# A top-2 mixture-of-experts block on one core: scores with tokens on the partitions, selection by comparing ranks, and row numbers of the first expert alone

**Profiler page.** The page is one execution under the profiler, slowest core; times in us unless marked ns, Lnnn a source line. Parts: engine busy times, 40 slices in busy tenths (PEclk is TensorE's granted clock), DMA queues, the critical chain, the costliest instruction groups (busy, mean ns, idle before and its releaser), DMA issues.

```text
span 585.9 us, 6140 instructions
## 1 busy us (share of the span) xinstructions
PE 489.2 (83%) x2123; PEld 354.5 (61%) x2123; DVE 410.2 (70%) x497; ACT 252.6 (43%) x341; POOL 128.5 (22%) x125
## 2 busy tenths in 40 slices
PE   0447999999899861689999999999999999999800
PEld 0345777777677641576766676667766776667300
DVE  0777579997797988577675657665776567665446
ACT  3534333232444460265464545555564546463102
POOL 3022445665444233100001000101010101000150
PEclk9957999999999995689999999999999999999965
DMA  8999523756937250658899999999999999945184
GB/s 274 411 391 393 206 106 144 287 190 242 400 142 271 118 214 2 252 184 318 311 355 365 397 371 367 397 401 378 373 380 410 379 371 367 375 163 180 51 316 171
DMA packets 47507, 167.36 MB, mean 286 GB/s; under 512 B 3552, under 2 KB 4096, under 8 KB 47488
## 3 DMA queue, kind: packets, MB, share of 16 engines
q1 hardware_dynamic: 39104, 143.15, 65.1%
q0 software_dynamic: 6384, 22.57, 10.0%
q10 hardware_dynamic: 2000, 1.38, 0.8%
HBM read 154.52 MB, written 12.58 MB: 285 GB/s over the span
## 4 chain that ended last, share of the span: by engine, by line
PE 73%; DVE 14%; DMA 3%; issue 3%; ACT 3%; POOL 2%; SPq 0%; POOLq 0%; DVEq 0%; ACTq 0%
PE bank L1280 31%; PE bank L1287 19%; PE bank L1192 11%; PE bank L1234 5%; DVE acc L709 4%; PE bank L1268 3%; DVE work L872 2%; DMA x_sb<-in_x_dram 2%; POOL low L390 2%; DVE low L803 1%; PE bank L1294 1%; PE bank L1217 1%; DMA ring<-y_rows,slot_main 1%; PE bank L1179 1%; DVE ring L1129 1%
## 5 line engine op out<-in xcount | busy, mean ns | idle before, releaser
L797 DVE TENSOR_TENSOR low<-ring,high 128x1024 fp32r<-128x1024 f32 x124 | 147.6, 1222 | 34.2 <-ACT high L575 26.4
L575 ACT ACTIVATE high<-ring 128x1024 fp32r<-128x1024 f32 x128 | 130.4, 1059 | 31.2 <-PE bank L1280 31.2
L1287 PE MATMUL bank<-ring,work 128*128 128x512 f32 x256 | 112.6, 593 | 1.0 <-DVE acc L1010 1.0
L1280 PE MATMUL bank<-high 128*128 128x512 f32 x256 | 81.7, 401 | 3.8 <-DVE low L797 2.2
L1287 PEld LDWEIGHTS bank<-ring,work 128*128 128x128 f32 x256 | 47.5, 190 | 54.9 <-issue 53.6
L1280 PE MATMUL bank<-low,high 128*128 128x512 f32 x256 | 80.6, 396 | 0.0
L1280 PE MATMUL bank<-high,low 128*128 128x512 f32 x256 | 80.4, 396 | 0.0
L709 DVE SCALAR_TENSOR_TENSOR acc<-ring,c_act,acc 128x1024 f32<-128x1024 f32 x48 | 73.9, 1540 | 4.0
L390 POOL TENSOR_TENSOR low<-ring,high 128x512 fp32r<-128x512 f32 x32 | 49.5, 1547 | 49.5 <-ACT high L498 49.5
L1192 PE MATMUL bank<-high 128*128 128x512 f32 x128 | 54.5, 426 | 4.3 <-DVE low L732 2.8
L1280 PEld LDWEIGHTS bank<-high 128*128 128x128 f32 x256 | 47.8, 192 | 13.5 <-issue 4.3
(11 more groups left out here) (166 smaller groups left out, 588.3 us busy)
## 6 DMA issues: line engine op xcount, KB each, us to landing
ring<-in_w_gate_up_dram SPq DMA_DIRECT2D x32, 2048.0 KB, 14.0
ring<-in_w_down_dram SPq DMA_DIRECT2D x16, 2048.0 KB, 10.6
ring<-in_w_ada_dram SPq DMA_DIRECT2D x8, 2048.0 KB, 10.8
ring<-in_w_ada_dram SPq DMA_DIRECT2D x8, 1024.0 KB, 18.1
ring<-in_w_in_dram SPq DMA_DIRECT2D x8, 1024.0 KB, 15.1
y_rows<-acc POOLq DMA_DIRECT2D x15, 512.0 KB, 8.5
ring<-in_w_out_dram SPq DMA_DIRECT2D x2, 2048.0 KB, 7.7
x_sb<-in_x_dram SPq DMA_DIRECT2D x4, 512.0 KB, 9.6
```

The source lines that it names most:

```text
L575: nc.scalar.activation(wchunk[0][:, k % 4], ring_k[slots[k // 4]][:, k % 4, :], ACT.Copy).then_inc(gu_high, 1)
L797: V.tensor_tensor(wchunk[1][:, k % 4], ring_k[slots[k // 4]][:, k % 4, :], as_f32(wchunk[0][:, k % 4]), ALU.subtract).then_inc(gu_low, 1)
L1280: last = mm(bank[h][:], xselT[a][:, k, :], wchunk[w][:, k % 4, h * F:(h + 1) * F], start=k == 0 and q == 0, stop=k == KD - 1 and q == 2)
L1287: last = mm(bank[2 + h][:], hidT[:, k, :], ring_k[slot][:, k, h * HALF:(h + 1) * HALF], start=k == 0, stop=k == KF - 1)
```

**Old kernel.**

| what | before |
|---|---|
| time, median of 3 runs | 587.85 us (587.0 to 588.67) |
| profiled execution: its span | 585.9 us |
| PE busy, of the span | 489.2 us (83%) |
| DVE busy | 410.2 us (70%) |
| ACT busy | 252.6 us (43%) |
| POOL busy | 128.5 us (22%) |
| share of the chain that ended last | PE 73%, DVE 14%, DMA 3%, issue 3%, ACT 3%, POOL 2% |

**Reference program.**

```python
c_act = silu(c); mod = c_act @ w_ada + b_ada          # six rows of D: sh1 sc1 g1 sh2 sc2 g2
x  = x + g1 * (mix(modulate(rmsnorm(x, norm1_g), sh1, sc1)) @ w_out)
h2 = modulate(rmsnorm(x, norm2_g), sh2, sc2)
s   = sigmoid(h2 @ w_router)                           # (512, 16)
sel = s + router_bias
gscore = top_k(sel.reshape(..., 4, 4), 2)[0].sum(-1)   # the two best of each group, summed
best   = argmax(gscore)                                # one group a token
idx    = top_k(where(in_group(best), sel, -inf), 2)    # its two best experts
w = s[idx] / sum(s[idx])
out = sum over e of combine[:, e] * ((silu(h2 @ Wg[e]) * (h2 @ Wu[e])) @ w_down[e])
x = rmsnorm(x + g2 * out, final_g)
```

**Change tried.**

- The logits of a token tile are computed with h2's transpose as the stationary operand, so that tokens lie on the partitions and 16 experts in the columns. One sigmoid of 128x64 writes the scores; the transposes of the scores and the copy behind them go. A one-element sigmoid is issued ahead of it.
- The selection compares each value with the four of its group (128x256 elements for the experts, 128x64 for the groups), counts those that are greater, or equal and earlier, and keeps ranks below 2 (experts) and below 1 (groups).
- POOL's four subtractions of 128x1024 (low parts of expert 0's first four chunks) go to DVE: two before `weights`, two after the first gathered tokens are split.
- The first batch of row numbers holds one expert, the second one, the third two. The second gather waits for the second batch. A third batch is read, and a fourth compared, before the first expert.
- `weights` uses the mask of 128x64.
- The last three `ada` operations (two of them after h2 before) go to the output projection, between its residuals.

```diff
@@ -217,7 +217,7 @@
 
         block = ctx.enter_context(nc.Block())
         LOOP = 3
-        BATCHES = [(0, 2), (2, 4), (4, 8), (8, 12), (12, E)]
+        BATCHES = [(0, 1), (1, 2), (2, 4), (4, 8), (8, 12), (12, E)]
@@ -365,14 +365,17 @@
                 to, pattern=pattern, base=base, channel_multiplier=step, allow_small_or_imprecise_dtypes=True)
             iota(icnt[:], [[1, PAD]], 1, 0).then_inc(pads_ok, 1)
             nc.gpsimd.memset(before[:], 1.0).then_inc(pool_order, 1)
-            pool.wait_ge(pool_order, 2)
+            nc.gpsimd.memset(earlier[:], 1.0).then_inc(pool_order, 1)
+            pool.wait_ge(pool_order, 3)
+            nc.gpsimd.affine_select(out=earlier[:], in_=earlier[:], compare_op=ALU.is_gt, fill=0.0, base=0,
+                                    pattern=[[1, GRP], [-1, GRP]], channel_multiplier=0).then_inc(const_ok, 1)
 
@@ -398,10 +401,6 @@
                 pool.wait_ge(h2_ok, 2 * t + 2)
                 pool.dma_start(h2_dram[t * P:(t + 1) * P, :], h2[t]).then_inc(h2_stored[t], 16)
 
-            for k in range(4):
-                pool.wait_ge(gu_high, k + 1)
-                nc.gpsimd.tensor_tensor(wchunk[1][:, k], ring_k[4][:, k, :], as_f32(wchunk[0][:, k]),
-                                        ALU.subtract).then_inc(gu_low, 1)
             for t in range(NT):
@@ -414,7 +413,7 @@
                 pool.dma_start(y_dram[e * P:(e + 1) * P, :], y_sb[e % 2]).then_inc(stored[e % 2], 16)
 
             for e in range(2):
-                pool.wait_ge(idx_ok, 1)
+                pool.wait_ge(idx_ok, e + 1)
                 gather(idx_main[:, e:e + 1], xg[e], gathered[e])
             for e in range(E):
@@ -598,13 +597,11 @@
                     act.wait_ge(ms2_ok, t)
                     lo = t if t > 1 else 0
                     nc.scalar.activation(stat[:, 1, lo:t + 1], stat[:, 3, lo:t + 1], ACT.Sqrt).then_inc(root2_ok, 1)
+            nc.scalar.activation(root_warm[:], ones[:, 0:1], ACT.Sigmoid)
             for t in range(2, NT):
                 h2T_copy(t)
-                if t == 3:
-                    act.wait_ge(logit_pe, NT)
-
-                cols = slice((t - 2) * 2 * P, (t - 1) * 2 * P)
-                nc.scalar.activation(scoreT[:, cols], bank[4 + t][0:E, cols], ACT.Sigmoid).then_inc(score_ok, 1)
+            act.wait_ge(logit_pe, NT)
@@ -847,8 +844,9 @@
             split_out_low(1)
             residual(0, NT - 1)
             residual(1, 0)
-            ada_next(1)
+            ada_next(2)
             residual(1, 1)
+            ada_next(len(todo))
             norm2_mean(0, 2)
             norm2_root(1, 0, 2)
             norm2_rows(0, 0)
@@ -865,76 +863,53 @@
             norm2_root(3, 3, 4)
             norm2_rows(3, 0)
             norm2_rows(3, 1)
-            ada_next(len(todo))
...
+            TG, N1 = NT * EG, NT * E
+
+            def four(i, n=4):
+                return work[:, i * N1:(i + n) * N1]
+
+            def pairs(ap, of):
+                lead = ap.rearrange("p (a i) -> p a i", i=of)
+                n = lead.shape[1]
+                return lead.unsqueeze(2).to_broadcast([P, n, of, of]), lead.unsqueeze(3).to_broadcast([P, n, of, of])
+
+            def ranks(values, n, to, more, tie):
+
+                other, own = pairs(values, GRP)
+                shape = lambda ap: ap.rearrange("p (a i j) -> p a i j", i=GRP, j=GRP)
+                first = earlier[:].rearrange("p (i j) -> p i j", i=GRP).unsqueeze(1).to_broadcast([P, n, GRP, GRP])
+                tt(shape(more), other, own, ALU.is_gt)
+                tt(shape(tie), other, own, ALU.is_equal)
+                tt(shape(tie), shape(tie), first, ALU.mult)
+                tt(more, more, tie, ALU.add)
+                link(V.tensor_reduce(to, more.rearrange("p (a j) -> p a j", j=GRP), AX_X, ALU.add))
+
+            te = lambda ap: ap.rearrange("p (t e) -> p t e", t=NT)
+            tge = lambda ap: ap.rearrange("p (a i) -> p a i", i=GRP)
 
             dve.wait_ge(bias_in, 16)
-            dve.wait_ge(const_ok, 9)
+            dve.wait_ge(const_ok, 10)
             for t in (1, 2):
                 dve.wait_ge(h2_stored[t], 16)
-            dve.wait_ge(score_pe, 1)
-            link(V.tensor_copy(s, bank[6][:, 0:NT * E]))
...
+            dve.wait_ge(score_ok, 1)
+            s, sel = route[0], four(8, 1)
+            tt(te(sel), te(s), bias_bc[:].unsqueeze(1).to_broadcast([P, NT, E]), ALU.add)
+            two, kept = four(9, 1), four(10, 1)
+            ranks(sel, TG, two, four(0), four(4))
+            link(V.tensor_scalar(two, two, 2.0, None, ALU.is_lt))
+            tt(kept, two, sel, ALU.mult)
+            score, place_g = four(11, 1)[:, 0:TG], four(11, 1)[:, TG:2 * TG]
+            link(V.tensor_reduce(score, tge(kept), AX_X, ALU.add))
+            ranks(score, NT, place_g, four(0, 1), four(4, 1))
+            link(V.tensor_scalar(place_g, place_g, 1.0, None, ALU.is_lt))
+            mask = route[14][:, 0:N1 // 2].bitcast(BF16)
+            in_best = place_g.unsqueeze(2).to_broadcast([P, TG, GRP])
+            V.tensor_tensor(tge(mask), tge(two), in_best, ALU.mult).then_inc(mask_ok, 1)
@@ -944,10 +919,12 @@
 
             def token_numbers(b):
 
-                for e in range(*BATCHES[b], 2):
-                    q = place.rearrange("p (t e) -> p t e", t=NT)[:, :, e:e + 2]
-                    ins = V.tensor_tensor(onehot[:, :, e:e + 2, :], q.unsqueeze(3).to_broadcast([P, NT, 2, P]),
-                                          iota_1[:].unsqueeze(1).unsqueeze(1).to_broadcast([P, NT, 2, P]), ALU.is_equal)
+                first, end = BATCHES[b]
+                for e in range(first, end, 2):
+                    n = min(2, end - e)
+                    q = place.rearrange("p (t e) -> p t e", t=NT)[:, :, e:e + n]
+                    ins = V.tensor_tensor(onehot[:, :, e:e + n, :], q.unsqueeze(3).to_broadcast([P, NT, n, P]),
+                                          iota_1[:].unsqueeze(1).unsqueeze(1).to_broadcast([P, NT, n, P]), ALU.is_equal)
                 ins.then_inc(hot_ok, 1)
 
...
-                link(V.tensor_reduce(combine[:, 0, :], low, AX_X, ALU.add))
-                link(V.tensor_reduce(combine[:, 1, :], high, AX_X, ALU.add))
-                tt(tile4(5), combine[:, 0, :], combine[:, 1, :], ALU.add)
-                link(V.reciprocal(tile4(5), tile4(5)))
-                tt(combine[:, :, :], combine[:, :, :], tile4(5).unsqueeze(1).to_broadcast([P, 2, NT]), ALU.mult)
+                own, lead = four(0, 1), four(1, 1)[:, 0:NT]
+                wide = lead.unsqueeze(2).to_broadcast([P, NT, E])
+                tt(te(own), te(mask), desc[:].unsqueeze(1).to_broadcast([P, NT, E]), ALU.mult)
+                link(V.tensor_reduce(lead, te(own), AX_X, ALU.max))
+                tt(te(m_low), te(own), wide, ALU.is_equal)
+                tt(m_high, mask, m_low, ALU.subtract)
+                for i, m in enumerate((m_low, m_high)):
+                    tt(own, m, s, ALU.mult)
+                    link(V.tensor_reduce(combine[:, i, :], te(own), AX_X, ALU.add))
+                tt(lead, combine[:, 0, :], combine[:, 1, :], ALU.add)
+                link(V.reciprocal(lead, lead))
+                tt(combine[:, :, :], combine[:, :, :], lead.unsqueeze(1).to_broadcast([P, 2, NT]), ALU.mult)
 
             m_low, m_high = route[12], route[13]
             token_numbers(0)
@@ -981,9 +953,12 @@
             V.tensor_copy(counts, bank[7][:, NT * E:(NT + 1) * E]).then_inc(rank_ev, 1)
             read_numbers(0)
             token_numbers(1)
-            weights()
             read_numbers(1)
             token_numbers(2)
+            split_low(0, range(2), *gate_up_place(0, False))
+            read_numbers(2)
+            weights()
+            token_numbers(3)
             dve.wait_ge(rank_ev, 2)
 
 
@@ -1043,6 +1018,7 @@
 
             dve.wait_ge(gate2_ok, 2)
             tokens_low(0)
+            split_low(0, range(2, 4), *gate_up_place(0, False))
 
@@ -1053,15 +1029,14 @@
                 if not (isinstance(e, int) and e == 0):
                     rows(e - 1, 0 if odd else 1, free)
 
-            dve.wait_ge(gu_low, 4)
             expert(0, False, None)
-            read_numbers(2)
-            token_numbers(3)
-            expert(1, True, None)
             read_numbers(3)
             token_numbers(4)
+            expert(1, True, None)
+            read_numbers(4)
+            token_numbers(5)
             expert(2, False, None)
-            read_numbers(4)
+            read_numbers(5)
             with dve.Fori(LOOP, E - 1, 2) as e:
                 expert(e, True, (e - 1) * 8)
                 expert(e + 1, False, (e - 1) * 8)
+                    last = mm(bank[6][:, t * E:(t + 1) * E], h2T[:, k, :], wr[:, k, :], start=k == 0, stop=k == KD - 1)
                 last.then_inc(logit_pe, 1)
 
             pe.wait_ge(x2_ok, NM)
             spread(5, 0, gate2_pe)
 
 
             pe.wait_ge(mask_ok, 1)
-            pe.wait_ge(const_ok, 9)
-            for b in range(2):
```

(36 more changed lines are left out.)

**Outcome.** The kernel needs nearly the same time, 0.48% less.

The kernel after takes 584.84 us (median of 4 runs, 584.2 to 585.38), the kernel before 587.66 us in the runs beside it (4 runs, 587.0 to 588.67). The ratio is 0.9952, with a 95% interval of 0.9938 to 0.9967: 2.8 us faster, where 8.3 were forecast.

A forecast was written before the change was run, and what follows sets the result against it. The prediction took PE, busy throughout the expert loop, to pass on nearly whole what the stretch between logits and first expert gains. Its terms summed to minus 8.3 us, giving 579.5 us, between 576.5 and 582.5.

The forecast's parts named there:

- Scores without transposes and copy: Between the logits and the bias addition: dropping the scores' transposes and copy was to save 1.1 us.
- The selection: From bias addition to the mask's matmuls: 5.1 us instead of 14.2 with POOL idle and fewer steps, minus 9.1.
- Row numbers for one expert alone: Before the first row numbers are read: comparison of 0.65 us for 1.22 and half the matmuls, minus 0.8 us.
- DVE's longer queue before the first expert: From row numbers read to first matmul: DVE becomes last to arrive, about 11.2 us where 8.8 were, plus 2.4.
- The sums in the projection: Output projection: three sums of 1.3 us each, two falling into DVE waits, one there already, plus 0.3 us.
- The loop shifts whole: Expert loop: PE is busy throughout, so the sum of minus 8.3 us reaches the end, giving 579.5 us.
- the feared lack of them: Expert loop: later weight requests leave it waiting for weights, 5 us lost; with a dearer rank chain 590 us; slower 0.02.
- the two late subtractions: DVE's two later low-part subtractions for the first expert were to stay ahead of PE; no size given.

**Why the prediction was wrong, and where it was right.**

The kernel gained 2.8 us where 8.3 were forecast. The main cause is TensorE's clock in the new logits. With 128 stationary and 16 moving columns the granted clock fell from 1.00 (2.4 GHz) to 0.50 (1.2 GHz) just before the logits of the second of four tiles, with PE busy for 3.06 us of the 4 before 204 us and for 3.83 of the 4 behind; three tiles' logits took 3.6 us instead of 1.9, two sets of transposes 1.95 instead of 1.09, and the last logits ended 6.3 us later than before. The kernel after with the same 16 columns read eight times over, and nothing else changed but where the sigmoid finds its 16 columns, kept the clock at 1.00 and took 578.75 us: 6.1 less than the kernel after. With the old logits alone put back into the kernel after it took 579.43 us.

- *Scores without transposes and copy: minus 1.1 us.* This is the step that failed. The sum has no term for the logits themselves: it took their pace, and with it the clock, as unchanged. From the end of the last logits to the bias addition 1.14 us became 0.39, as a sigmoid remains, so the dropped transposes and copy saved 0.75 us; but the last logits ended 6.3 us later, and the term came out as plus 5.55.
- *The selection: minus 9.1 us, mostly contention between DVE and POOL.* Right: from the bias to the mask's matmuls it went from 14.21 to 5.07 us, minus 9.14. With POOL's four subtractions put back into the kernel after it took 12.8 us: four DVE operations beside them were stretched, three with two inputs to 2.3 to 2.5 us and a `tensor_scalar` to 1.76, near the 2.4 us of one POOL subtraction, while the reduction between them took 0.42, as without POOL. The Trainium skill says in "SBUF — State Buffer", section "Who interferes with whom", that a DVE operation with two SBUF inputs contends with a GpSimd operation that reads SBUF, that `tensor_scalar` can contend too, and that a reduction on this chip never does. The trace agrees in all three.
- *Row numbers for one expert alone: minus 0.8.* Right: from the mask's matmuls to the read of the first row numbers 3.03 us became 2.24.
- *DVE's longer queue before the first expert: plus 2.4.* The mechanism was right and the size too large: 8.83 us from the read to the first product became 10.48, plus 1.65. In the kernel after ACT began to copy the gathered tokens at 235.26 us, but DVE was at its comparisons until 237.3 us and only then began their low parts. The estimate was 11.2 us. Its comparisons, subtractions, weights and reads add up to 9.5 us and took 9.70 (227.60 to 237.30 us); the remaining 1.7 us for the split of the gathered tokens was mis-sized, since the first product starts as soon as half of their low parts are there, 0.78 us after DVE began them.
- *The sums in the projection: plus 0.3.* They cost nothing: they fell whole into waits for PE and ACT. The norm began 0.3 us earlier, but DVE was as much ahead before the first of them.
- *The loop shifts whole.* Right for the loop: minus 3.7 us at the third expert's first product and minus 3.7 at the end of the last. The way from the first expert's first product (minus 2.7) to the end of the span (minus 2.9) has two more terms that the sum left out: minus 0.9 in the first two experts, most of it where the clock came back sooner, and plus 0.75 behind the loop, at the last gather. They nearly cancel, by luck. PE waited for no weights in the loop, so the feared lack of them didn't come, and the two late subtractions kept ahead of PE as foreseen: from 240 to 252 us it was busy throughout.

The terms as measured, up to the first product, are +5.55 - 9.14 - 0.79 + 1.65 = -2.73 us. With 128 moving columns the first product comes 8.78 us earlier than before and the time is 8.8 us shorter. That this is near the 8.3 us of the forecast is in part luck: the term of the scores is minus 0.57 there instead of minus 1.1, DVE's queue plus 1.67 instead of plus 2.4, and the sums nothing instead of plus 0.3. The clock's 6.1 us is somewhat more than the 5.5 us that were missing.

The prediction took the granted clock of 1.00 in the stretch of the logits for given and didn't ask whether the changed matmuls would keep it, though the clock of the kernel before is seen to move, to 0.62 and 0.50 in the stretches right behind (215 to 229 and 229 to 240.8 us).

**What to carry to other kernels.**

Before narrowing the moving operand of the few matmuls between two dense stretches, look at the granted clock there: it can cost more than the work that is saved, and reading the same columns several times can be cheaper than reading them once. When tiny DVE operations take microseconds, look at what POOL runs in that moment, and compare their time with that of one POOL operation; taking that work to DVE itself can pay, though DVE has more to do. Check each gain at the event that starts the next dense stretch, since several good steps can hide one bad one in a sum that still comes out faster.

**What the runs showed of the hardware.**

The profile's busy share of PE didn't tell which way the clock would go. It was higher where the clock had fallen (3.83 of 4.00 us between 204 and 208 us in the kernel after, as much for the weight loads) than where it held (2.92 with 128 columns), in part because the same work takes longer at the lower clock. Ahead of the fall the two were alike: between 200 and 206 us, the stretch at whose end the clock fell in the kernel before with the new logits alone, PE was busy for 4.88 us there and for 4.93 us with 128 columns, where the clock held. The Trainium skill, in "TensorE: Matmul & The Clock Gate", section "What's actually happening", says that the clock follows how busy the PE has been recently; of the busy time that a profile shows these traces don't bear that out, and the measurement decides. What exactly the chip counts these runs don't settle. They show only that the width of the moving operand, with all else equal, turned the outcome.

Nor do they settle when the clock returns. In the kernel after it was at 1.00 again from 225 to 227 us, behind four matmuls with 512 moving columns (219.74 us, 3.76 us long). In the kernel before with the new logits alone, and in the kernel after with POOL's subtractions put back, whose logits were slow too, the same four matmuls (from 217.48 and from 218.76 us) were followed by 0.50 until the first expert.

The weight loads slowed with the clock as the matmuls did: those of the logits took 295 ns in the mean in the kernel after, over both clocks, and 192 ns with 128 columns at 1.00.
